# One stage for the sample's delta rule, the delta outputs' norm and the prompt memory's keys and values

## The edit

The five stages between the prompt's delta rule and the sparse attention become one (`delta_ends`), and the store of the prompt's state moves into the last stage of the prompt's delta rule. The four stages of the prompt memory (load, norm, keys, values) leave `memory` and run in `delta_ends` as well. The copies of the sample's queries, keys and values and the trip of its decay and beta through DRAM move into the prompt's delta rule, and so do the loads of the first half of the memory's key weights. The store of the sample's states is no longer waited for at the end of its stage, but ahead of the first write to its buffer in the sparse attention. The memory attention, called in the mixer's scope now, lies in buffers that the mixer has finished with. The core of the diff:

```diff
+                for dst, first in ((sample.kq[:, :, 0], H), (sample.kq[:, :, 1], 0), (sample.vv[:], 2 * H)):
+                    nc.vector.tensor_copy(dst.rearrange("p (b h) -> p b h", b=B),
+                                          conv[:, first:first + H, T:TOK].rearrange("p h b -> p b h"))
...
-        with stage(g, "stored") as (block, stored):
-            @block.sync
-            def _(sp):
-                sp.dma_start(d["p_delta"].rearrange("l b h k v -> k (l b) h v")[:, ds(l, 1), :, :]
-                             .rearrange("k a h v -> k (a h) v"), S[:]).then_inc(stored, 16)
-                sp.wait_ge(stored, 16)
-
...
+                    if c0 + PAIR == TT:
+                        for x in range(PAIR):
+                            sp.wait_ge(level_m[x], LEVELS - 1)
+                        for u in range(2):
+                            sp.dma_start(mem.slot(u), mem.weights(u)).then_inc(mem.w_in[u], 16)
+                        sp.wait_ge(vec, V[f"S{PAIR - 1}"])
+                        sp.dma_start(d["p_delta"].rearrange("l b h k v -> k (l b) h v")[:, ds(l, 1), :, :]
+                                     .rearrange("k a h v -> k (a h) v"), S[:]).then_inc(stored, 16)
+                        sp.wait_ge(stored, 16)
+
+
+class Sample:
...
+def delta_ends(g, l, d, sample, mem, o_all, ot, oat, s_stored):
...
+            @block.vector
+            def _(dve):
+                count = [0]
+
+                def step(ins, name=None):
+                    count[0] += 1
+                    ins.then_inc(vec, 1)
+                    dve.wait_ge(vec, count[0])
+                    if name:
+                        V[name] = count[0]
+
+                step(nc.vector.memset(o_all[:, TT, :, :], 0.0))
+                step(nc.vector.tensor_tensor(prod[:], kq[:, :, 0], kq[:, :, 1], ALU.mult), "prod")
+                sqf = sq[:].rearrange("p t (h v) -> p (t h) v", h=H)
+                first = of[:, 0:G]
+                step(nc.vector.tensor_tensor(sqf, first, first, ALU.mult))
+                step(nc.vector.tensor_reduce(oss[:, 0, 0:G], sqf, AX.X, ALU.add))
+                step(nc.vector.tensor_scalar(oss[:, 1, 0:G], oss[:, 0, 0:G], 1.0 / DK, EPS, ALU.mult, ALU.add), "o_mean")
+                dve.wait_ge(mem_squared, MT_)
+                step(nc.vector.tensor_scalar(mss[:, 1, :], mss[:, 0, :], 1.0 / D, EPS, ALU.mult, ALU.add), "mem_mean")
+                dve.wait_ge(rooted, 1)
+                step(nc.vector.reciprocal(mss[:, 3, :], mss[:, 2, :]), "mem_rate")
+                dve.wait_ge(rooted, 2)
+                step(nc.vector.reciprocal(oss[:, 3, 0:G], oss[:, 2, 0:G]))
+                step(nc.vector.tensor_tensor(first, first, oss[:, 3, 0:G].unsqueeze(2).to_broadcast([P, G, DK]), ALU.mult))
+                dve.wait_ge(gains_in, 32)
+                for t in range(MT_):
+                    dve.wait_ge(mem_turned, t + 1)
+                    for b in range(2):
+                        last = nc.vector.tensor_tensor(
+                            srcT[:, 4 * b:4 * b + 4, t * P:(t + 1) * P],
+                            g.ps[:, 4 + 2 * t + b, :].rearrange("p (k t) -> p k t", k=4),
+                            mgain[:, 0, 4 * b:4 * b + 4].unsqueeze(2).to_broadcast([P, 4, P]), ALU.mult)
+                    last.then_inc(mem_placed, 1)
+                step(nc.vector.tensor_tensor(first, first, gain.unsqueeze(1).to_broadcast([P, G, DK]), ALU.mult))
+                dve.wait_ge(squashed, 2)
+                step(nc.vector.tensor_tensor(sq[:], sq[:], g.nat[:, 0:TT, 0:H * DK], ALU.mult))
+                step(nc.vector.tensor_tensor(o3[:, 0:TT], o3[:, 0:TT], sq[:], ALU.mult), "gated")
+                step(nc.vector.tensor_tensor(sqn, sqn, g.nat[:, TT, 0:H * DK], ALU.mult))
+                dve.wait_ge(rated, 2)
+                dve.wait_ge(multiplied, 1)
+                step(nc.vector.tensor_tensor(t1[:], dots[:, :, 0], egf, ALU.mult))
+                step(nc.vector.tensor_tensor(t1[:], vv[:], t1[:], ALU.subtract))
+                step(nc.vector.tensor_tensor(u[:], t1[:], bbf, ALU.mult), "u")
+                step(nc.vector.tensor_tensor(t1[:], dots[:, :, 1], egf, ALU.mult))
+                step(nc.vector.tensor_tensor(prod[:], u[:], sums, ALU.mult))
+                step(nc.vector.tensor_tensor(o[:].rearrange("p h b -> p b h"), bh(t1[:]), bh(prod[:]), ALU.add), "o")
+                dve.wait_ge(rows_turned, 1)
+                step(nc.vector.tensor_copy(rows.rearrange("n a x -> n (a x)"), g.ps[0:N, 3, 0:2 * P]))
+                step(nc.vector.tensor_tensor(ud[:], rows[:, 1:2, :].to_broadcast([N, N, DK]),
+                                             g.ident[0:N, 0:N].unsqueeze(2).to_broadcast([N, N, DK]), ALU.mult), "ud")
+                step(nc.vector.tensor_tensor(S[:], S[:], egf.unsqueeze(2).to_broadcast([P, N, DK]), ALU.mult))
+                dve.wait_ge(o_turned, 1)
+                step(nc.vector.tensor_copy(o3[0:B, TT, :], g.ps[0:B, 4, :]))
+                new = of[:, G:]
+                step(nc.vector.tensor_tensor(sqs, o3[:, TT], o3[:, TT], ALU.mult))
+                step(nc.vector.tensor_reduce(oss[:, 0, G:], sqs.rearrange("p (h v) -> p h v", h=H), AX.X, ALU.add))
+                step(nc.vector.tensor_scalar(oss[:, 1, G:], oss[:, 0, G:], 1.0 / DK, EPS, ALU.mult, ALU.add), "new_mean")
+                for i in range(N // 4):
+                    dve.wait_ge(outer, i + 1)
+                    step(nc.vector.tensor_tensor(S[:, 4 * i:4 * i + 4, :], S[:, 4 * i:4 * i + 4, :],
+                                                 g.ps[:, OUTER[i % 3], :].rearrange("p (n v) -> p n v", n=4), ALU.add),
+                         f"added{i}")
+                    if i == 3:
+                        dve.wait_ge(rooted, 3)
+                        step(nc.vector.reciprocal(oss[:, 3, G:], oss[:, 2, G:]))
+                        step(nc.vector.tensor_tensor(new, new, oss[:, 3, G:].unsqueeze(2).to_broadcast([P, H, DK]), ALU.mult))
+                        step(nc.vector.tensor_tensor(new, new, gain.unsqueeze(1).to_broadcast([P, H, DK]), ALU.mult))
+                        step(nc.vector.tensor_tensor(o3[:, TT], o3[:, TT], sqn, ALU.mult), "new_gated")
+
+            @block.scalar
+            def _(act):
+                nc.scalar.activation(eg[:], ab[:, :, 0:H], ACT.Exp).then_inc(rated, 1)
+                nc.scalar.copy(bb[:], ab[:, :, H:2 * H]).then_inc(rated, 1)
+                act.wait_ge(mem_in, 16)
+                for t in range(MT_):
+                    nc.scalar.activation(srcT.rearrange("p k n -> p (k n)")[:, t * D:(t + 1) * D], src[:, t, :], ACT.Square,
+                                         accum_out=mss[:, 0, t:t + 1]).then_inc(mem_squared, 1)
+                act.wait_ge(vec, V["mem_mean"])
+                nc.scalar.activation(mss[:, 2, :], mss[:, 1, :], ACT.Sqrt).then_inc(rooted, 1)
+                nc.scalar.activation(oss[:, 2, 0:G], oss[:, 1, 0:G], ACT.Sqrt).then_inc(rooted, 1)
+                act.wait_ge(vec, V["mem_rate"])
+                for t in range(MT_):
+                    nc.scalar.mul(src[:, t, :], src[:, t, :], mss[:, 3, t:t + 1]).then_inc(mem_scaled, 1)
+                nc.scalar.activation(sq[:], g.nat[:, 0:TT, 0:H * DK], ACT.Sigmoid).then_inc(squashed, 1)
+                nc.scalar.activation(sqn, g.nat[:, TT, 0:H * DK], ACT.Sigmoid).then_inc(squashed, 1)
+
+                def keep(j):
+                    act.wait_ge(kv_full, j + 1)
+                    dst = mem.mk if j < 2 else mem.mv
+                    nc.scalar.copy(dst[:, :, (j % 2) * 256:(j % 2 + 1) * 256],
+                                   g.ps[:, 6 + j % 2, :].rearrange("p (t n) -> p t n", t=MT_)).then_inc(kv_out, 1)
+
+                def take(t, bank):
+                    nc.scalar.copy(ot[:, :, t * P:(t + 1) * P],
+                                   g.ps[:, bank, :].rearrange("p (k n) -> p k n", k=H)).then_inc(tile_out, 1)
+                keep(0)
+                for t in range(TT):
+                    act.wait_ge(tile_turned, t + 1)
+                    take(t, t % 2)
+                keep(1)
+                act.wait_ge(vec, V["new_mean"])
+                nc.scalar.activation(oss[:, 2, G:], oss[:, 1, G:], ACT.Sqrt).then_inc(rooted, 1)
+                keep(2)
+                keep(3)
+                act.wait_ge(last_turned, 1)
+                take(TT, 3)
...
+            @block.tensor
+            def _(pe):
+                def project(j):
+                    pe.wait_ge((*mem.w_in, w_in2, w_in3)[j], 16)
+                    if j >= 2:
+                        pe.wait_ge(kv_out, j - 1)
+                    for t in range(MT_):
+                        for k in range(KD):
+                            last = nc.tensor.matmul(g.ps[:, 6 + j % 2, t * 256:(t + 1) * 256], srcT[:, k, t * P:(t + 1) * P],
+                                                    mem.slot(j % 2)[:, k, :], start=(k == 0), stop=(k == KD - 1))
+                    last.then_inc(kv_full, 1)
+
+                def turn(t, bank):
```

(199 more changed lines are left out.)

76 lines of the change are left out of this document (14 added, 62 removed).

## The computation

```python
def gated_delta_recurrent(q, k, v, g, beta, S0):      # the sample: 8 requests x 4 heads, S is 128 x 128
    def step(S, xs):
        qt, kt, vt, gt, bt = xs
        S = S * jnp.exp(gt)[..., None, None]
        pred = jnp.einsum('bhk,bhkv->bhv', kt, S)
        S = S + jnp.einsum('bhk,bhv->bhkv', kt, bt[..., None] * (vt - pred))
        return S, jnp.einsum('bhk,bhkv->bhv', qt, S)
...
def dn_output(o, z, gain, dtype):                     # prompt and sample
    on = o * lax.rsqrt(jnp.mean(o * o, axis=-1, keepdims=True) + NORM_EPS) * gain.astype(F32)
    y = on * jax.nn.silu(z.astype(F32)).reshape(B, T, DN_HEADS, DN_DV)
...
def mem_kv(mem, g, w_mk, w_mv):                       # mem is 256 x 1024, the weights 1024 x 512
    m = rms_norm(mem, g)
    return ((m @ w_mk).reshape(B, M, MEM_HEADS, MEM_HEAD_DIM), (m @ w_mv).reshape(B, M, MEM_HEADS, MEM_HEAD_DIM))
```

## The kernel as it stood

| | before |
|---|---|
| median of 3 runs | 5969.54 us (5967.22 to 5975.81) |
| profiled execution | 5974.63 us, span 5972.7 us |
| mean granted TensorE clock | 0.92 |
| PE matmul busy | 5270.0 us (88%) |
| VectorE busy | 2893.2 us (48%) |
| ScalarE busy | 1367.7 us (23%) |
| GpSimd busy | 379.3 us (6%) |
| DMA | 713.80 MB, mean 120 GB/s |

### Profiler output for the unedited kernel

The page is one execution under the profiler, slowest core; times in us unless marked ns, Lnnn a source line. Parts: engine busy times, 40 slices in busy tenths (PEclk is TensorE's granted clock), DMA queues, the critical chain, the costliest instruction groups (busy, mean ns, idle before and its releaser), DMA issues. The chain is left out here.

```text
span 5972.7 us, 67792 instructions
## 1 busy us (share of the span) xinstructions
PE 5270.0 (88%) x23974; PEld 4140.6 (69%) x23974; DVE 2893.2 (48%) x6596; ACT 1367.7 (23%) x2154; POOL 379.3 (6%) x406
## 2 busy tenths in 40 slices
PE   7598578789999999999876975778899999999997
PEld 4367435568888888888744774446678888888886
DVE  1477441213677874444305774411137778644443
ACT  1021020212233433222200210202123333332222
POOL 6110020001000000000071100100010000000000
PEclk9798669889999999999988986688999999999998
DMA  3120111323333556555321201112243334555553
GB/s 111 56 65 1 31 39 47 120 78 130 137 139 131 193 201 210 191 191 196 127 93 56 59 1 31 49 50 106 78 145 140 138 132 185 220 201 194 193 195 120
DMA packets 351216, 713.80 MB, mean 120 GB/s; under 512 B 57977, under 2 KB 172490, under 8 KB 348298
## 3 DMA queue, kind: packets, MB, share of 16 engines
q1 hardware_dynamic: 332618, 605.92, 30.0%
q10 hardware_dynamic: 2304, 67.11, 2.6%
q0 software_dynamic: 16064, 37.82, 2.0%
HBM read 565.51 MB, written 145.20 MB: 119 GB/s over the span
## 5 line engine op out<-in xcount | busy, mean ns | idle before, releaser
L2710 PE MATMUL ps<-hh,uh 128*128 128x512 f32 x2048 | 827.5, 404 | 0.0
L2710 PE MATMUL ps<-hh,ul 128*128 128x512 f32 x2048 | 802.9, 392 | 0.0
L2710 PE MATMUL ps<-hl,uh 128*128 128x512 f32 x2048 | 801.2, 391 | 0.0
L2592 DVE TENSOR_TENSOR vl<-vraw,vh 128x1024 fp32r<-128x1024 f32 x256 | 313.6, 1225 | 756.3 <-ACT vh L2690 756.3
L2795 PE MATMUL ps<-vh,zh 128*128 128x512 f32 x2048 | 632.5, 390 | 7.1 <-DVE zl L2595 7.1
L2795 PE MATMUL ps<-vl,zh 128*128 128x512 f32 x2048 | 631.8, 390 | 0.0
L2795 PE MATMUL ps<-vh,zl 128*128 128x512 f32 x2048 | 631.7, 390 | 0.0
L2690 ACT CAST vh<-vraw 128x1024 fp32r<-128x1024 f32 x256 | 269.7, 1054 | 957.2 <-PE ps L2795 948.4
L2420 DVE TENSOR_TENSOR ul<-raw,uh 128x1024 fp32r<-128x1024 f32 x256 | 313.0, 1223 | 357.1 <-PE ps L2710 354.2
L2795 PEld LDWEIGHTS ps<-vh,zh 128*128 128x128 f32 x2048 | 385.4, 188 | 87.7 <-issue 7.9
L2710 PEld LDWEIGHTS ps<-hh,ul 128*128 128x128 f32 x2048 | 386.4, 189 | 83.4
(11 more groups left out here) (542 smaller groups left out, 6678.2 us busy)
## 6 DMA issues: line engine op xcount, KB each, us to landing
raw<-peer_ut SPq DMA_DIRECT2D x256, 512.0 KB, 3.4
vraw<-peer_v SPq DMA_DIRECT2D x256, 512.0 KB, 3.3
acts<-ht SPq DMA_DIRECT2D x256, 256.0 KB, 2.2
gates<-gates_out ACTq DMA_DIRECT2D x16, 4096.0 KB, 13.4
gt<-gates SPq DMA_DIRECT2D x64, 1024.0 KB, 7.8
acts<-acts SPq DMA_DIRECT2D x256, 256.0 KB, 3.5
wb<-w_in SPq DMA_DIRECT2D x8, 2048.0 KB, 7.6
wb<-peer_wq SPq DMA_DIRECT2D x8, 2048.0 KB, 8.2
```

What stands on the lines that cost most here:

```text
L2592: nc.vector.tensor_tensor(vlow[:, w, :], vraw[:, w % 2, :], value(vhigh[:, w, :]), ALU.subtract).then_inc(v_low, 1)
L2710: last = nc.tensor.matmul(g.ps[:, A_BANK + slot % 2, :], u, h2[y][:, k, :], start=(k == 0 and m == 0), stop=(k == KD - 1 and m == 2))
```

## On the chip

The edit saved 2.8% of the run time.

| | before | after |
|---|---|---|
| median of 8 runs each | 5971.95 us (5964.81 to 5978.12) | 5806.84 us (5802.71 to 5811.09) |
| span of the profiled execution | 5972.7 us | 5807.1 us |
| mean granted TensorE clock | 0.92 | 0.935 |
| TensorE matmul busy | 5270.0 us (88%) | 5237.7 us (90%) |

The ratio of after to before is 0.9723, 95% interval 0.9712 to 0.9734: 165 us less, about 83 us a layer. TensorE executes the same 23974 matmul records, and its busy time fell by 32 us only; the rest of the gain is time in which it no longer stands idle.

What follows compares the result with a forecast made beforehand. No single engine bounds the touched stretches: TensorE waits for loads or VectorE between short stages with barriers. A layer gains 63 + 11 - 2 = 72 us, two layers 144, giving 5825 us, range 5795 to 5860.

Steps and rivals of the forecast that it cites:

- the memory's own stretch: From the merge's last addition to the residual stream's norm: 64 us before, forecast to vanish but for about 1 us.
- the length of the joint stage: From the prompt's last delta step to the sparse attention: set by TensorE's order, forecast at 78 to 90 us against 94.
- The wait for the memory's load and norm: In the joint stage: forecast to take 12 us, as in the kernel before.
- transposing the outputs: In the joint stage: forecast to take about 5 us.
- dot products with their sum: The sample's dot products in the joint stage: 14 us at the old pace, forecast at some 9.
- small steps and barriers: In the joint stage: forecast to add 6 to 8 us.
- the gain of the first stretch: From the prompt's delta rule to the sparse attention: forecast 4 to 16 us shorter despite the added memory work; 11 summed.
- The lower gain: Low end of the first stretch's forecast gain: 4 us, with the stretch at 90 us against 94.
- the deferred store: Wait for the state's store, put off into the sparse attention: forecast to give back 1 or 2 us a layer.
- the memory attention: Forecast to keep its work, in other buffers; no gain counted for it.
- the higher clock: Expected for the sample's dot and outer products with TensorE busy ahead: 14 us each becoming some 9 and about 8.
- The way to the other side: Lower clock doubles stage projections and transposes to some 75 us, attentions lose 50 a layer: near 5985 us; slower had 0.02.

## Afterwards

### Why the prediction came true, and which terms were off

The main cause of the measured outcome, 165 us less, is idle time of TensorE that is gone. In the first layer TensorE stood idle for 87.7 us of the two stretches that the change touches (158.5 us long), and stands idle for 19.5 us of the one that is left (77.0 us): 68 of the 81 us gained. The other 13 are the same matmuls at a higher clock. The outcome is the sum of three steps, each of them measured by a kernel that lacks the next one:

| kernel | time, us | stretch, layer 1 / 2, us | memory's own stages, us a layer | step |
|---|---|---|---|---|
| before | 5971.95 | 94.2 / 94.2 | 64.3 | |
| delta stages fused, memory apart | 5907.52 | 63.7 / 60.6 | 64.7 / 65.1 | 64 us |
| memory's work in the same stage, behind the rest | 5863.07 | 103.0 / 105.9 | none | 44 us |
| memory's work mixed in (the change) | 5806.84 | 77.0 / 75.2 | none | 56 us |

The stretch is the time from the last step of the prompt's delta rule to the sparse attention. The last column is the difference of the times of two rows. The two middle times are medians of four runs, with intervals of some 10 to 13 us to either side, but the stretches, read from the traces, give the same steps: 64, some 43 and 57 us.

- **Fusing the delta stages, 64 us.** In the first layer TensorE was busy for 34.6 us in the fused stretch, as long as before, and all 30.6 us gained are idle time; in the second 30.6 of the 33.6 are. Of the 64 us, 17 are the wait for the store of the sample's states: with this wait alone put back, the changed kernel took 5837.98 us, and its two stretches were 7.7 and 9.5 us longer. The rest of this step is not split by a run.
- **The memory's work in the same stage, behind the rest, 44 us.** Its keys and values cost 64.7 us in stages of their own in the first layer, with TensorE idle for 29.0, and 103.0 - 63.7 = 39.3 us behind the rest, with TensorE idle for 8.0 more. The load and the norm run while TensorE waits for VectorE's work on the delta outputs, and the weights are there in time.
- **The mixed order, 56 us.** The same work cost 77.0 - 63.7 = 13.3 us when TensorE's order put it between the waits of the delta work. Of the 26.0 us that this saves in the first layer, 17.6 are TensorE's idle time and 8.4 its pace.

So two independent pieces of work that fill each other's waits, on all engines in the second step and in TensorE's own order in the third, are 100 of the 165 us. By the other way to count, one stage in place of nine without the mixed order is 109 of the 165, and the order alone 56. The ends of the stages themselves are the small part of that. In the kernel before, ScalarE idled 0.96 us across the end of the memory's last stage, ahead of the residual's norm; eight such ends a layer are some 8 us, 16 us in all, as an estimate from this one. No run took only the barriers away.

On a wait that is put late, the Trainium skill, "DMA: Bandwidth & Descriptors", section "Rules for kernel authors", says to issue a transfer early, compute, and wait on its semaphore late. The trace agrees: the store took 10.0 us from issue to landing and no engine waited for it.

Point by point:

- The prediction took the memory's own stretch away, 63 us a layer. The trace has 64.26 us before and 1.0 after: right.
- It took TensorE's order to set the length of the joint stage, and added up its terms, which holds. The wait for the memory's load and norm was put at 12 us and is 13.3 (666.93 to 680.27); transposes and placing 6, measured 5.1; four projections 32, measured 8.8 + 8.0 + 7.2 + 7.2 = 31.1; transposing the outputs 5, measured 3.1; dot products with their sum 9, measured 11.9; outer products 8, measured 7.7; small steps and barriers 6 to 8, measured 4.8. These terms add up to 78 to 80 us; 77.0 was measured in the first layer. Three of them are off by 2 to 3 us, the dot products up, the transposing of the outputs and the small steps down, and they cancel in part. VectorE's norm and gate ran under the projections, as it said: they ended at 692.1, and TensorE came to the outputs at 694.0.
- The term that was mis-sized is the gain of the first stretch, put at 4 to 16 us, of which the sum used 11. The lower gain, a stretch of 90 us, belongs to dot and outer products that stay at their old 14 us each, which the prediction itself did not expect. The stretch gained 17.2 and 19.0 us, 14 us more than twice 11. With the two terms below on the deferred store (4 us) and the memory attention (5 us), that makes 23; the gain of 165 us was 21 above the forecast of 144, and the forecast time of 5825 us was 18 too high.
- It took the dot and outer products to run at the higher clock with TensorE busy ahead of them. Half right: the outer products, three at a time between projections, ran at a granted clock of 1.00, which is 2.4 GHz, and halved from 14.0 to 7.7 us. The dot products went from 13.8 to 11.25 us only, at a mean clock of 0.62: it fell while they ran.
- It had the deferred store take back 1 or 2 us a layer, of which the sum used 2, as a wait in the sparse attention. There is no such wait: the first write to the buffer comes 2 us after the landing. The sparse attention took 133.2 and 132.4 us before, 134.8 and 129.2 after.
- It took the memory attention as unchanged. From the residual's norm to the output projection it took 119.5 us in place of 121.9, and 2.4 us less in the second layer as well, at a clock of 0.83 in place of 0.80. That is 5 us of the whole that the sum did not have.
- The way to the other side, a lower clock through the whole stage and a hold-up of both attentions, did not come: the second half of the stage, from 710.8 us on, had a clock of 0.96, and neither attention was held up. Its sum was off too: 37 us for projections and transposes at twice their time and 50 for the attentions, against the 72 gained, are 15 us a layer more, near 6000 us and not 5985.

### What to carry to other kernels

Where a row of short stages makes TensorE wait for VectorE, look for work elsewhere in the program that needs nothing of them, and put it between the waits in TensorE's own order. Moving it into the same stage but behind the rest gave less than half of what the two moves gave together, so write the order down as a sum by TensorE's queue, wait by wait, and take that sum as the forecast. A store at the end of a stage is best waited for at the next write to its buffer.

### What the runs showed of the hardware

The clock was less simple than "busy gives the higher level". Busy tables of the kernel after, for the first projection, the dot products and the first outer products (the granted clock is the third number from the end):

```profile
685.30:694.10 8.80, 8.77 (x34) 7.44 (x35) 7.45 (x4) 0.00 (x0) 0.00 (x0) 0.81 0.00 0
696.30:707.50 11.20, 11.20 (x67) 11.20 (x65) 0.00 (x0) 0.77 (x2) 0.00 (x0) 0.62 0.22 78
...
718.70:721.40 2.70, 2.70 (x7) 1.02 (x6) 2.60 (x4) 1.87 (x2) 0.00 (x0) 1.00 0.48 127
```

All three windows have TensorE busy with almost no gap, at 0.81, 0.62 and 1.00. Cut finer, the dot products began at the higher level and fell to the lower one while they ran:

```profile
696.30:698.00 1.70, 1.70 (x19) 1.70 (x17) 0.00 (x0) 0.77 (x2) 0.00 (x0) 1.00 1.02 359
698.00:700.00 2.00, 2.00 (x16) 2.00 (x15) 0.00 (x0) 0.00 (x0) 0.00 (x0) 0.73 0.40 133
700.00:702.00 2.00, 2.00 (x11) 2.00 (x11) 0.00 (x0) 0.00 (x0) 0.00 (x0) 0.50 0.00 0
```

With the memory's work moved behind the rest, the dot products stayed at 0.50 for all of 13.5 us, and the outer products, in a row, at 0.50 for 16 us, although TensorE was busy for 14.3 of these; the projections after them had 1.00. The Trainium skill, "TensorE: Matmul & The Clock Gate", section "What's actually happening", says that a hardware monitor sets the clock by how busy TensorE has been recently, and that activity releases the throttle. The rise with the projections agrees. That the clock fell during 11 us of dot products without a gap in the record does not, if busy is what the profile lists as busy; what tells these instructions from the projections for the monitor is not settled by these runs.

The pace of unchanged parts also differs from one profiled execution to another: the part ahead of the stretch ended between 664.6 and 671.0 us in the six traces, and the second layer's sparse attention took 124.1 us at a clock of 0.72 and 135.1 us at 0.66 for the same instructions. Differences of a few microseconds a layer are therefore read from the stretch itself, not from the total.
